# Moving VectorE's modulation reads between the four pauses around attention in a decoder-layer kernel

## What was changed

`ADA_AT` moves reads of tiles between the pauses. The tiles read at each, before and after:

| where VectorE reads | before | after |
|---|---|---|
| ahead of the masks | up to 25 | up to 28 |
| after the kv latent | 26, 27 | 29, 30 |
| after the first softmax | 28 | 31 |
| after the second softmax | 29, 30 | none |
| after attention | 31 to 39 | 32 to 39 |

```diff
-ADA_AT = (26, 28, 29, 31)
+ADA_AT = (29, 31, 32, 32)
```

## The computation

```python
mod = (silu(c) @ w_ada + b_ada).reshape(B, 6, 1, D_MODEL)      # w_ada: 2048 x 12288, float32
shift1, scale1, gate1, shift2, scale2, gate2 = mod's six rows
h = rmsnorm(x, g_pre_mix) * (1 + scale1) + shift1
proj = h @ w_in                                               # latents, q, k, v
o = concat(rmsnorm(mla_group(...)), rmsnorm(moba_group(...)))
x = x + gate1 * rmsnorm(o @ w_out, g_post_mix)
h2 = rmsnorm(x, g_pre_ffn) * (1 + scale2) + shift2
y2 = peer(h2, w_peer_q, sub_k1, sub_k2, u_experts, v_experts)  # top-k, then gathered rows
x = x + gate2 * rmsnorm(y2, g_post_ffn)
```

## The kernel as it stood

| what | value |
|---|---|
| time, median of 3 | 765.68 us (763.59 to 766.07) |
| profiled execution: time, span of the slowest core | 759.36 us, 757.5 us |
| spans of the 8 cores | 750.7 to 757.5 us |
| granted TensorE clock of the cores | 0.707 to 0.728 |
| PE, DVE, ACT, POOL busy | 452.5, 317.2, 68.4, 83.9 us (60, 42, 9, 11%) |
| DMA | 251.06 MB, mean 331 GB/s over the span |
| queue of `ring` and the gathers (q0) | 157.29 MB, 60.5% |
| queue of `wring` (q1) | 93.02 MB, 36.6% |
| chain that ended last | DMA 70%, PE 16%, DVE 9%, issue 2%, ACT 2%, POOL 1% |

### Profiler output for the unedited kernel

One profiled execution on the slowest core, in us unless ns is written; L12 is line 12 of the kernel. 1 busy time (PEld: TensorE's weight loads), 2 busy tenths in 40 slices (PEclk: granted clock), 3 DMA queues, 4 the chain that ended last, 5 costly groups with the idle time before them and its releaser, 6 DMA issues.

```text
span 757.5 us, 4766 instructions; the slowest of 8 cores (750.7 to 757.5 us)
## 1 busy us (share of the span) xinstructions
PE 452.5 (60%) x1924; PEld 185.7 (25%) x1924; DVE 317.2 (42%) x383; ACT 68.4 (9%) x157; POOL 83.9 (11%) x111
## 2 busy tenths in 40 slices
PE   0519369949966565877561147357745556656554
PEld 0417257737422122323310001012101010101000
DVE  0865567546543260042784243002543333333333
ACT  2100010100200000032200002001010000000001
POOL 1000000000000000000010000000232222223210
PEclk9859869979988888979775555657755555555555
DMA  8999999999999999979999999999999999999994
GB/s 250 343 334 339 348 343 328 345 340 347 338 345 345 345 338 340 345 254 305 348 339 343 350 337 343 358 349 336 340 343 337 348 314 342 343 343 340 327 337 165
DMA packets 24227, 251.06 MB, mean 331 GB/s; under 512 B 2951, under 2 KB 3719, under 8 KB 3847
## 3 DMA queue, kind: packets, MB, share of 16 engines
q0 software_dynamic: 15408, 157.29, 60.5%
q1 hardware_dynamic: 8208, 93.02, 36.6%
q10 hardware_dynamic: 590, 0.45, 0.2%
HBM read 250.10 MB, written 0.26 MB: 331 GB/s over the span
## 4 chain that ended last, share of the span: by engine, by line
DMA 70%; PE 16%; DVE 9%; issue 2%; ACT 2%; POOL 1%; ACTq 0%; DVEq 0%; POOLq 0%; SPq 0%
DMA rows<-v_experts,idx 24%; DMA ring<-w_ada 23%; DMA wring<-w_p 12%; DMA wring<-w_pq 8%; DVE acc L807 4%; PE ps L392 4%; DMA wring<-w_out 3%; PE ps L379 2%; PE ps L633 2%; PE ps L544 1%; PE ps L374 1%; PE ps L455 1%; PE ps L398 1%; POOL rows L313 1%; DVE acc L804 1%
## 5 line engine op out<-in xcount | busy, mean ns | idle before, releaser
L807 DVE SCALAR_TENSOR_TENSOR acc<-ring,small,acc 128x1024 f32<-128x1024 f32 (+1 forms) x105 | 182.8, 1741 | 107.8 <-DMA ring<-w_ada 105.0
L999 DVE SCALAR_TENSOR_TENSOR dump<-rows,ps 128x1024 f32<-128x1024 f32 x64 | 75.6, 1219 | 129.1 <-DMA rows<-u_experts,idx 129.1
L633 PE MATMUL ps<-rows,mixw 128*32 128x512 f32 x256 | 57.2, 983 | 83.2 <-DMA rows<-v_experts,idx 83.2
L392 PE MATMUL ps<-wring,hT 128*128 128x512 f32 x128 | 73.1, 723 | 39.7 <-DMA wring<-w_p 38.9
L310 POOL DMA_DIRECT2D ring<-w_ada x40 | 21.9, 549 | 385.4 <-DVE acc L807 384.6
L379 PE MATMUL ps<-hT,wring 128*128 128x256 f32 x256 | 59.5, 386 | 0.0
L599 PE MATMUL ps<-hbw,sel 96*128 96x512 bf16 x128 | 58.2, 609 | 0.0
L544 PE MATMUL ps<-wring,oT 128*32 128x512 f32 x128 | 25.0, 937 | 46.7 <-DMA wring<-w_out 46.7
L313 POOL DMA_INDIRECT rows<-u_experts,idx x32 | 30.1, 942 | 183.9 <-DVE gateT L988 102.1
L379 PEld LDWEIGHTS ps<-hT,wring 128*128 128x128 f32 x256 | 47.3, 190 | 11.9 <-issue 6.2
L392 PEld LDWEIGHTS ps<-wring,hT 128*128 128x128 f32 x128 | 28.2, 232 | 84.1 <-DMA wring<-w_p 48.2
(11 more groups left out here) (192 smaller groups left out, 291.9 us busy)
## 6 DMA issues: line engine op xcount, KB each, us to landing
ring<-w_ada POOLq DMA_DIRECT2D x40, 2048.0 KB, 31.2
wring<-w_p SPq DMA_DIRECT2D x16, 1408.0 KB, 28.6
wring<-w_out SPq DMA_DIRECT2D x8, 2048.0 KB, 20.6
wring<-w_pq SPq DMA_DIRECT2D x8, 2048.0 KB, 29.1
wring<-w_p SPq DMA_DIRECT2D x8, 1600.0 KB, 27.3
wring<-w_gate SPq DMA_DIRECT2D x5, 2048.0 KB, 19.3
ring<-w_gate POOLq DMA_DIRECT2D x3, 2048.0 KB, 43.4
wring<-w_uq SPq DMA_DIRECT2D x3, 1536.0 KB, 12.3
```

The costliest lines, as they stand in the source:

```text
L392: mm(ps[:, n, :], hT[:, k, t * P:(t + 1) * P], w_tile(m)[:, c * 512:(c + 1) * 512], start=k == 0, stop=k == KD - 1)
L633: last = mm(ps[block_rows(j), 0, :], mixw[:, t, :], rows[:, ROWS + t % ROWS, j * CB:(j + 1) * CB], start=t == 0, stop=t == OWN - 1)
L807: ins = stt(a, src, cs[:, k:k + 1], a, ALU.mult, ALU.add)
L999: stt(dump[hf][:, :], rows[:, t % ROWS, hf * (D // 2):(hf + 1) * (D // 2)], 1.0, flat(ps[:, bank:bank + 2, :]), ALU.mult, ALU.mult, accum_ ...
```

## Measured

The kernel now needs 1.2% more time.

The changed kernel takes 774.64 us (median of 4; 771.59 to 776.95) against 764.83 us for the kernel before (median of 4; 763.59 to 766.07): ratio 1.0118, 95% interval 1.0085 to 1.0151, slower by 1.2%. The profiled execution took 771.59 us; its slowest core is core 7, with a span of 769.8 us (cores 760.4 to 769.8). Some executions of every kernel are slower as a whole, with the cores of one half of the chip at a lower clock, and medians and ratios in this document are of the others, which leaves out one of the ten with one tile more read during `p2`. The same instructions do the same work: 4766 instructions and 251.06 MB in both. What differs most is when the DMA stands still.

A forecast was written before the change was run, and what follows sets the result against it. The prediction took the DMA as the bound, both weight streams together moving about 340 GB/s nearly all the time. Its terms, -5.8 + 5 + 2, about +1 us, gave 766.8 us, range 761 to 773.

The forecast's parts named there:

- the chain: Earlier VectorE reads request tiles 32 to 34 before 326 us; these slow p2, attention starts late, a new hole opens behind it.
- The extra requests are taken from the projection's weights: Before attention: tiles 32 to 34 share the DMA with the last three p2 tiles, 1.40 MB in 10 us instead of 3.46.
- Attention starts 14.5 us later: At the end of p2: its last three tiles take 31 us instead of 12.5, of which TensorE's work hides some 4.
- The hole ahead of attention is filled, 5.8 us gained: At 330 to 340 us and the 10 us behind: tiles 32 to 34 fill the DMA hole, about 4.3 + 1.5 us.
- A new hole behind attention, 5 us and 2 us beside it: Loads allowed before tile 32's read finish near 392 us, the next request comes near 397: 5 us, plus 2 weakly filled.
- The sum: Over the whole kernel: -5.8 + 5 + 2, about +1 us, with both streams DMA-bound behind it as before.
- The other side, 760 us, if the projection is delayed less: Queues share otherwise, p2 is delayed less, no new hole opens, the 5.8 us are kept: 760 us; chance of faster 0.23.

## Looking back

### Why the prediction was wrong: the chain was right, the delay of attention was too small and the hole ahead of it stayed

The main cause of the slowdown: VectorE reads three more tiles of the modulation stream while TensorE waits for the weights of the second projection, so three more 2 MB requests share the DMA with those weights. This delays attention by 19 us, and the DMA then runs dry at a point behind attention beyond which nothing more can be requested. With VectorE's reads unchanged but these requests held back until the last weights ahead of the second softmax of attention had landed, the loss vanished (ratio 0.9998, interval 0.9978 to 1.0019, against 1.0118 with the change). The forecast was 766.8 us, range 761 to 773; the measured time is 774.6 us.

**The extra requests are taken from the projection's weights: right.** In 310 to 320 us the projection queue moved 3.46 MB before the change and 1.32 MB after it (predicted 1.40).

**Attention starts 14.5 us later: too small, 19.2 us measured** (325.9 to 345.1, means of the 8 cores). This is the term that was mis-sized. The forecast slowed only the last three projection tiles, and these do take what was said: from the start of the fourth-last tile to that of the last, 31.3 us instead of 17.1, 14.2 us more. The rest lies outside the three. The fourth-last tile itself starts 3.9 us later (307.1 against 303.2), since the extra requests move beside it already; with them held back it started at 303.2 again. And the last tile takes TensorE 1.1 us longer (in the slowest cores 5.40 against 3.63 us); between its waits TensorE was granted 0.65 to 0.83 of its clock in 310 to 350 us, where it had 1.00 in 310 to 330 us before. A simpler count comes nearer: the three tiles are 6.3 MB, 18.2 us of a full DMA at 345 GB/s, nearly all of it moved ahead of the projection's end.

**The hole ahead of attention is filled, 5.8 us gained: this did not happen.** All but 0.23 MB of the extra tiles had been moved by 332 us in the slowest core, ahead of the last projection tile, and then the ring was full again. The hole moved with the projection's end and kept its depth there: DMA share 0.56 and 197 GB/s before, 0.54 and 199 after. That it can be filled was shown by holding the same requests until the projection had ended: 330 GB/s there, and 4.1 us (0.5%) less than the kernel before. But in the changed kernel the miss costs little by itself. With the masks and the kv latent put back to 250 us, so that the requests went out later, the hole was mostly filled (334 against 300 GB/s at 340 to 360 us) and the one behind attention grew instead (200 against 270 GB/s at 380 to 400 us). Either way every core had moved the 131.7 to 131.9 MB that may be requested ahead of tile 32 before the next request went out, at 402.0 us in the changed kernel and 400.2 us in the other, and their times lie as close (ratios 1.0118 and 1.0091, with intervals that overlap).

**A new hole behind attention, 5 us and 2 us beside it: right in place and kind, too small.** It came where it was forecast, as VectorE reads tile 32: 100 GB/s in 400 to 410 us in the slowest core. By windows of 20 us and as a mean of the cores, 345 GB/s taken as full, the changed kernel loses 2.6 + 1.4 us at 340 to 380 us, and 4.3 + 4.7 + 0.9 = 9.9 us at 380 to 440 us. The kernel before loses 4.6 + 1.4 us at 320 to 360 us, and about 0.5 us in the 80 us behind.

**The sum.** Forecast: -5.8 + 5 + 2, about +1 us. Measured between 300 and 440 us: the changed kernel moves 43.3 MB, the kernel before 45.9, and 2.6 MB at 345 GB/s are 7.5 us. Of the 6 us that the forecast lacks, about 5 are the delay, by this estimate: the request behind tile 32 was forecast near 397 us and came at 402.0. The mean span of the cores grew by 10.8 us (753.9 to 764.7), but the two traces differ in the speed of the DMA (342 against 340 GB/s at 100 to 300 us), and the medians of the runs taken side by side differ by 9.8 us. What is left was not traced to a cause.

**The other side, 760 us, if the projection is delayed less:** it was, in the runs that kept the requests off it, and they were at or under the time of the kernel before.

**What it was not.** Late masks and a late kv latent: with these put back to 250 us and the extra tiles still read during the projection, the kernel stayed 0.9% slower (1.0091). Reading ahead as such: moving one tile each at the two later pauses changed nothing (1.0016). The clock of the attention stage: from the start of attention to its last sum took 45.2 us in the slowest core of either kernel (326.29 to 371.49, 349.00 to 394.19). Nor is the delay of attention paid in full: with one tile more read during the projection attention started 6.9 us late, no hole opened behind it, and the kernel was about 2.2 us slower, with an interval that reaches from none to 4.6 us.

### What to carry to other kernels

Where the DMA is the bound, count the us in which it stands still, and ask of each early request whose bytes it takes: the same three transfers cost 1.2% while a starved matmul waited for its weights, and gave 0.5% when they were sent some 30 to 50 us later, into time in which the DMA had nothing to do. Look also for the next point at which nothing more may be requested (here the shared accumulator), and count the bytes that may be moved ahead of it: a delay becomes a loss when the DMA has moved them all before the compute gets there. In the two kernels here that met this limit, a filled hole ahead of it was no gain: the same bytes were only finished sooner, and the next hole was longer. What counted was when the point was reached.

### What the runs showed of the hardware

Two busy queues shared the DMA by packets, not by bytes: 136 packets of the ring against 139 of the projection in 10 us, 1.97 against 1.40 MB. So the stream with the larger packets, which was not the urgent one, got 58% of the bytes. The last bytes of a queue that has nothing behind them can also come more slowly than the full rate would say: `w_uk` was worked out to land at 333 us and released its waiter at 339.1 us, and its queue moved 0.66 MB in 332 to 334 us, 0.39 and 0.13 MB in the next two stretches of 2 us, and almost nothing in 338 to 340.
